# Input matrix loaded in 512 KB pieces, and the turned y in two buffers

## The diff under test

The loads of `w_in` are issued in four pieces of four of the sixteen k each (512 KB). In tiles 1 to 10 SyncE issues two of them per tile: one after the fetches of y, ahead of the send of u, and one after the sends of k. An odd tile m takes the first two pieces of unit (m+5)/2, the even tile after it the last two, so the four pieces of one unit are spread over two tiles. Unit 2 is divided in the same way ahead of the tiles. The product waits for all four pieces, on semaphores of their own. The turned y has two buffers that take turns, and `y_copy` waits for the send of two tiles before; the room comes from eight of the small vectors of the setup, which now share it.

```diff
@@ -139,12 +139,13 @@
         frac, whole = s5b(GT, C), s5b(GT, C)
         s_sb, t1, t2, zz = s5b(GT, C), s5b(GT, C), s5b(GT, C), s5b(GT, C)
         x_prev = s5b(GT, C + 1)
-        y_sb = s5b(GT, CR)
         y_ch = [s5b(N) for _ in range(4)]
         k_sb = [s5b(2, P) for _ in range(2)]
         diag, ones_a = s5b(3, R), s5b(P)
         yc_sb = diag.rearrange("p a r -> p (a r)")[:, 0:2 * P]
-        small = [s5b(NS) for _ in range(16)]
+        y_sb = [s5b(GT, CR) for _ in range(2)]
+        small = [y_sb[i // 8].rearrange("p g c -> p (g c)")[:, NS * (i % 4):NS * (i % 4) + NS] if i % 8 < 4
+                 else s5b(NS) for i in range(16)]
         gain_rows = s5b(P)
 
         nat = carver(REG3, CONST)
@@ -208,6 +209,7 @@
         s_cneg, s_rsrow = sem("c_negated"), sem("rs_row_done")
         s_cpar, s_uout, s_yout = sem("c_loaded"), sem("u_in_dram"), sem("y_in_dram")
         ring = [sem(f"ring_full{i}") for i in range(8)]
+        s_win = [sem(f"w_in_loaded{i}") for i in range(2)]
         s_gmoe = sem("moe_gains_loaded")
         s_const, s_x0, s_stat = (sem("constants_ready"),
                                                sem("x_prev_cleared"), sem("stat_set"))
@@ -304,7 +306,7 @@
         D_BANK = (2, 3, 4, 5)
 
 
-        BEFORE = [8, 8, 4, 4, 0, 0, 0, 0]
+        BEFORE = [4, 4, 4, 4, 0, 0, 0, 0]
 
         block = ctx.enter_context(nc.Block())
 
@@ -318,7 +320,8 @@
             sp.wait_ge(s_par, 16 * 2)
             sp.wait_ge(s_cpar, 16 * 2)
             for n in range(2):
-                sp.dma_start(in_slot(n), w_in[:, n]).then_inc(ring[n], 16)
+                for i in range(4):
+                    sp.dma_start(in_slot(n)[:, 4 * i:4 * i + 4], w_in[:, n, 4 * i:4 * i + 4]).then_inc(s_win[n], 16)
 
 
             def u_send(m, j):
@@ -341,7 +344,7 @@
 
                 sp.wait_ge(s_yev, m + 1)
                 need(sp, s_ych, (m - 1) * (16 * GT))
-                sp.dma_start(y_dram[j % 2], flat(y_sb)).then_inc(s_yout, 16)
+                sp.dma_start(y_dram[j % 2], flat(y_sb[j % 2])).then_inc(s_yout, 16)
 
             def y_fetch(m, j):
 
@@ -360,34 +363,39 @@
                     sp.dma_start(k_dram[j % 2][:, 2 * i:2 * i + 2, (L - 1) * H:],
                                  k_sb[j % 2][32 * i:32 * i + H]).then_inc(s_kout, 16)
 
-            def w_in_unit(n):
+            def w_in_part(n, i):
 
                 sp.wait_ge(s_u, 2 * n - 2)
-                sp.dma_start(in_slot(n % 2), one(w_in, n)).then_inc(ring[n % 2], 16)
+                sp.dma_start(in_slot(n % 2)[:, 4 * i:4 * i + 4], w_in[:, n, 4 * i:4 * i + 4]).then_inc(s_win[n % 2], 16)
 
             u_send(0, 0)
             u_fetch(0, 0)
             u_send(1, 1)
             u_fetch(1, 1)
-            w_in_unit(2)
+            w_in_part(2, 0)
+            w_in_part(2, 1)
             k_send(0, 0)
             u_send(2, 2)
             u_fetch(2, 2)
             k_send(1, 1)
+            w_in_part(2, 2)
+            w_in_part(2, 3)
 
             def tiles(it):
                 for j in range(4):
                     m = it * 4 + j
-                    if m % 2 == 1 and (m + 1) // 2 + 2 < KT // 2:
-                        w_in_unit((m + 1) // 2 + 2)
+                    n = (m + 5) // 2 if m % 2 == 1 else (m + 4) // 2
+                    part = (lambda i: w_in_part(n, i + 2 * (1 - m % 2))) if 0 < m < 12 and n < KT // 2 else (lambda i: None)
                     if m >= 1:
                         y_send(m - 1, j + 3)
                         y_fetch(m - 1, j + 3)
+                    part(0)
                     if m + 3 < KT:
                         u_send(m + 3, j + 3)
                         u_fetch(m + 3, j + 3)
                     if m + 2 < KT:
                         k_send(m + 2, j + 2)
+                    part(1)
                     if m == KT - 4:
 
                         sp.wait_ge(s_u, KT)
@@ -610,11 +618,11 @@
                 need(act, s_yt, m)
                 act.activation(yc_sb, bank[7][:, 0:2 * P], ACT.Copy).then_inc(s_yc, 1)
 
-            def y_copy(m):
+            def y_copy(m, j):
 
                 act.wait_ge(s_yt, m + 1)
-                need(act, s_yout, m * 16)
-                act.activation(y_sb.rearrange("p (i b) c -> p b i c", b=2),
+                need(act, s_yout, (m - 1) * 16)
+                act.activation(y_sb[j % 2].rearrange("p (i b) c -> p b i c", b=2),
                                bank[7][:, 2 * P:4 * P].rearrange("p (b i c) -> p b i c", b=2, i=4),
                                ACT.Copy).then_inc(s_yev, 1)
 
@@ -692,7 +700,7 @@
                 for j in range(4):
                     m = it * 4 + j
                     if not (isinstance(m, int) and m == 0):
-                        y_copy(m - 1)
+                        y_copy(m - 1, j + 3)
                     if not (last and j == 3):
                         sines(m + 1, j + 1)
                         s_copy(m + 1)
@@ -710,7 +718,7 @@
                         gt_copy(m + 2)
 
             runs(act, 4, tiles, 1)
-            y_copy(KT - 1)
+            y_copy(KT - 1, KT - 1)
 
             gelu(2)
             gelu(3)
@@ -828,7 +836,7 @@
 
             def u_product(m, j, s2, n, between=lambda k: None):
 
-                pe.wait_ge(ring[s2], n * 16)
+                pe.wait_ge(s_win[s2], n * 64)
                 need(pe, s_uev, m - 1)
                 for k in range(KT):
                     last = pe.matmul(bank[j % 2][:, 0:T], in_slot(s2)[:, k, P * (j % 2):P * (j % 2) + P],
```

## The program it belongs to

```python
def s5_mixer(h, w_in, a_re, a_im, log_dt, b_re, b_im, c_re, c_im, d_skip, w_glu):
    u = (h @ w_in).astype(F32).reshape(bsz, t_len, S5_GROUPS, S5_GROUP)
    ...
    # per group of 16 channels: x[t] = abar * x[t-1] + bbar @ u[t];  y[t] = Re(c @ x[t])
    y_meta, h_re, h_im = chunk_scan(u[:, :N_META], zeros, zeros)
    ...
    y = y + d_skip.astype(F32).reshape(S5_GROUPS, S5_GROUP) * u
    z = jax.nn.gelu(y.reshape(bsz, t_len, MIX_WIDTH))
    vg = z @ w_glu
    return vg[..., :D_MODEL] * jax.nn.sigmoid(vg[..., D_MODEL:])

# the layer
h = h + s5_mixer(rms_norm(h, norm_mix), ...)
h = h + hier_moe(rms_norm(h, norm_ffn), ...)    # 32 experts, top 2 of one group
```

## Where the time went without the edit

| | before |
|---|---|
| time, median of 3 runs | 1586.41 us (1585.56 to 1597.07) |
| profiled execution: its own time / span in the trace | 1592.55 us / 1590.8 us |
| TensorE matmul busy | 1448.2 us (91%) |
| VectorE / ScalarE / GpSimd busy | 436.8 / 225.8 / 87.3 us |
| mean granted TensorE clock | 0.97 |
| chain that ended last: PE / DMA / SyncE's queue | 50% / 35% / 10% |
| y to DRAM, share of that chain | 6% |
| issues of the y fetches, of the u fetches | 3%, 3% |
| load of `w_in`: transfers, size, median to landing | 8, 2048 KB, 12.0 us |
| y to DRAM | 128 KB |
| u to DRAM: transfers, size, median to landing | 16, 136 KB, 1.9 us |

### Profiler output for the unedited kernel

One profiled execution on the slowest core, in us unless ns is written; L12 is line 12 of the kernel. 1 busy time (PEld: TensorE's weight loads), 2 busy tenths in 40 slices (PEclk: granted clock), 3 DMA queues, 4 the chain that ended last, 5 costly groups with the idle time before them and its releaser, 6 DMA issues.

```text
span 1590.8 us, 20286 instructions
## 1 busy us (share of the span) xinstructions
PE 1448.2 (91%) x8065; PEld 886.9 (56%) x8065; DVE 436.8 (27%) x819; ACT 225.8 (14%) x502; POOL 87.3 (5%) x172
## 2 busy tenths in 40 slices
PE   5897677958999999999999999999999999997996
PEld 3686565747888887445444444454454454452542
DVE  5885556720100003111111111122121121120212
ACT  5442222311000001100000000000000000000004
POOL 3032222210000000000000000000000000000000
PEclk9998888979999999999999999999999999998998
DMA  8255545466493533989999999999999999999993
GB/s 220 69 121 109 109 114 110 68 154 144 158 371 106 188 129 149 380 376 428 426 422 429 424 425 429 426 424 429 427 424 428 426 425 427 427 424 424 396 377 125
DMA packets 140743, 479.85 MB, mean 302 GB/s; under 512 B 49328, under 2 KB 104672, under 8 KB 107264
## 3 DMA queue, kind: packets, MB, share of 16 engines
q1 hardware_dynamic: 135280, 468.41, 75.7%
q0 software_dynamic: 4448, 9.56, 3.0%
q10 hardware_dynamic: 960, 1.15, 0.3%
HBM read 471.48 MB, written 7.59 MB: 301 GB/s over the span
## 4 chain that ended last, share of the span: by engine, by line
PE 50%; DMA 35%; SPq 10%; DVE 3%; issue 2%; ACT 0%; DVEq 0%; POOLq 0%; POOL 0%; ACTq 0%
DMA arena<-in_moe_w_down 25%; PE bank L1104 17%; PE bank L1130 13%; PE bank L1017 12%; DMA y_dram<-arena 6%; SPq L350 3%; SPq L335 3%; DMA u_dram<-arena 2%; SPq L360 1%; PE bank L1060 1%; PE bank L834 1%; DVE arena L1237 1%; PE bank L1075 1%; PE bank L1183 1%; DMA arena<-in_meta_tokens 1%
## 5 line engine op out<-in xcount | busy, mean ns | idle before, releaser
L1104 PE MATMUL bank<-arena 128*64 128x512 f32 x2048 | 449.0, 595 | 9.6 <-issue 8.0
L1104 PEld LDWEIGHTS bank<-arena 128*64 128x64 f32 x2048 | 148.7, 137 | 294.6 <-issue 292.7
L1017 PE MATMUL bank<-arena 128*128 128x256 f32 x1024 | 226.8, 383 | 0.0
L1130 PE MATMUL bank<-arena 128*64 128x512 f32 x960 | 209.3, 594 | 17.4 <-DMA arena<-in_moe_w_down 17.4
L1017 PEld LDWEIGHTS bank<-arena 128*128 128x128 f32 x1024 | 195.1, 192 | 26.4
L1641 DVE TENSOR_TENSOR arena<-arena,bank 128x512 f32<-128x512 f32 x120 | 82.5, 688 | 447.0 <-PE bank L1075 447.0
L834 PE MATMUL bank<-arena 128*128 128x272 f32 x512 | 152.4, 420 | 1.6 <-DVE arena L1357 1.6
L1130 PEld LDWEIGHTS bank<-arena 128*64 128x64 f32 x960 | 70.4, 137 | 145.9 <-issue 145.6
L1060 PE MATMUL bank<-arena 128*128 128x128 f32 x1024 | 119.7, 275 | 0.0
L1060 PEld LDWEIGHTS bank<-arena 128*128 128x128 f32 x1024 | 116.9, 192 | 0.8 <-issue 0.8
L1075 PE MATMUL bank<-arena 128*128 128x256 f32 x480 | 115.9, 392 | 0.0
(11 more groups left out here) (193 smaller groups left out, 867.5 us busy)
## 6 DMA issues: line engine op xcount, KB each, us to landing
arena<-in_moe_w_gate SPq DMA_DIRECT2D x64, 2048.0 KB, 18.9
arena<-in_moe_w_up SPq DMA_DIRECT2D x64, 2048.0 KB, 23.4
arena<-in_moe_w_down SPq DMA_DIRECT2D x64, 2048.0 KB, 26.0
arena<-in_s_w_glu SPq DMA_DIRECT2D x16, 2048.0 KB, 13.4
arena<-in_s_w_in SPq DMA_DIRECT2D x8, 2048.0 KB, 12.0
arena<-k_dram POOLq DMA_DIRECT2D x128, 64.0 KB, 4.3
u_dram<-arena SPq DMA_DIRECT2D x16, 136.0 KB, 1.9
arena<-u_dram SPq DMA_DIRECT2D x128, 17.0 KB, 1.9
```

What stands on the lines that cost most here:

```text
L1017: last = pe.matmul(bank[2 * (j % 2) + half][:, 0:N], in_slot(s2 + half)[:, k, P * (j % 2):P * (j % 2) + P], zT[:, k, :], start=(k == 0), s ...
L1104: last = pe.matmul(bank[j % 2][SL * i:SL * i + SL, :], xg[:, KT // 2 * half + k, SL * (j % 2):SL * (j % 2) + SL], gu_slot((2 * g + i) % 8) ...
L1130: last = pe.matmul(bank[4 + c % 2][SL * i:SL * i + SL, :], hid[i][:, f, :], dn_slot(u % 8)[:, f % 2, 512 * c:512 * c + 512], start=(f == 0 ...
```

## Expected

It took SyncE's chain of issues and waits to bound the sixteen tiles; five loaded pairs at 44 against 39.8 us add 21 us, later stages unchanged, giving 1607 us, 8 in 10 between 1586 and 1625.

## Timing with the edit

The kernel now needs 1.2% more time.

The changed kernel takes 1610.61 us (median, 1609.47 to 1612.43) against 1590.47 us for the kernel before (now the median of four runs), a ratio of 1.0125 with a 95% interval of 1.0079 to 1.0171: about 20 us slower.

A forecast was written before the change was run, and what follows sets the result against it.

The forecast's parts named there:

- What bounds the stage: In the sixteen state-space tiles, SyncE's chain of small transfers and waits sets the pace; TensorE does not bound them.
- The second y buffer: In the sixteen tiles, a second buffer for y frees ScalarE and TensorE but not SyncE; no size given.
- Lateness: In the odd tile, the last piece lands 4.5 us in; y is sent near 6.5 us, u near 16.
- late tile: Tile directly after a load's last piece: about 24 us; with its partner of about 20, a pair of 44 against 39.8.
- The price of a piece: In SyncE's queue, each of four pieces holds a transfer back 2.8 us; three more issues cost 0.42 us each.
- the tile without lateness: The other tile of a pair that carries a load, put at about 20 us.
- The sum: Over the sixteen tiles, five pairs with loads add 21 us together; later stages stay as they are.

## Review

### Why the prediction was right, and which of its terms were off

The main cause of the loss is that the last piece of each load comes too late: it is issued directly ahead of the odd tile in which SyncE sends the y and the u that TensorE makes only after that piece, and TensorE stood idle for 81.5 us waiting for these loads. With nothing changed but the pieces one tile earlier the kernel took 1577.6 us (1.0% under the kernel before), where the changed kernel took 1610.6 us. With whole loads and no pieces, but issued just as late, it took 1641.9 us (ratio 1.0305).

- **What bounds the stage.** The forecast said that SyncE's one chain of issues and waits sets the pace of the tiles and that TensorE does not. Right: TensorE waited 60.8 us for whole loads issued one tile later, and the time stayed at that of the kernel before (ratio 0.9998). With the loads issued two tiles later TensorE waited 109.0 us; its lead over SyncE was used up, and the kernel took 49 us more than the kernel before.
- **The second y buffer** was said to free ScalarE and TensorE but not SyncE. Right: alone it gave a ratio of 0.999, and taking it out of the changed kernel left that at 1612.8 us.
- **Lateness.** The forecast had the last piece land 4.5 us into the odd tile, y sent near 6.5 us and u near 16 us. In tile 5 of the changed kernel's trace the piece lands 3.4 us after its issue, y is sent after 6.6 us and u after 17.4 us. The order of events is the forecast one. That y is on time is partly luck: the piece was 1.1 us early, and the first four matmul records took 1.1 us more than in the tile that the forecast had read (2.18 against 1.08 us). The price of lateness was too low: a pair cost 43.8 us against 37.2 us with the same pieces a tile earlier, 6.6 us, where the forecast's late tile of 24 us against a partner of 20 left 4. One part not counted is the clock: after its wait TensorE runs at the granted clock 0.50 for 6 us, and u is copied 14.0 us after the product's start (187.31 to 201.27), where the forecast had taken 11.3 us from a tile of the kernel before that ran at 1.00 (240.54 to 251.82).
- **The price of a piece** is the term that was off on the other side. The whole load had held the y transfer back 11.1 us, and the forecast took a quarter of that, 2.8 us, for each of four pieces, and 0.42 us for each of three more issues. Added to a pair without loads (32.2 us, twice 16.1) this gives 44.7 us for a pair that is in time; the 20 us that the forecast gave the tile without lateness, 40 us for a pair, are less than its own prices and are not worked out in it. Both are too high: with the pieces a tile earlier a pair took 37.2 us, against 39.7 with a whole load. Behind a piece y took 3.3 to 3.9 us there in tiles 5 to 8, not 4.6, and u took 3.8 to 4.0 us, which is what u took in a tile without any load (4.00 us at 305.33 in the kernel before). In that tile the fetches of k can still be under way beside u: GpSimd issues them from 300.70 to 304.95. With the early pieces u is sent 3.5 us after the last of them is issued (205.80 to 209.34) and waits for the piece instead. That the one wait replaces the other is read from these times; no run took the fetches of k away.
- **The sum.** The forecast counted five pairs of +4.2 us, 21 us in all. The product with `w_glu` behind the tiles starts 20.9 us later. It is made up otherwise: -1.2 us up to tile 3 (139.74 against 140.95), +14.8 us over the four pairs from tile 3 to tile 11 (to 312.77 against 299.15), and +7.3 us from tile 11 on, whose y and u come late once more, since the last piece of all is issued directly ahead of it. The total came out at 1610.6 us against the forecast 1607. A pair was forecast at 44 us and took 43.8, but of the two terms in it the pair in time was 2.8 us too high (40 against 37.2) and lateness 2.6 us too low (4 against 6.6), and they nearly cancelled. So the mechanism was right, but the closeness of the sum is in part luck, and the forecast did not see that the same pieces issued in time would gain 1%.

The waits of SyncE behind its own load rest on the order in one queue. The Trainium skill says in "DMA: Bandwidth & Descriptors", section "Queues, rings and completion order", that each DMA engine consumes the descriptors of one ring in order. The traces agree for whole loads: the y transfer took 12.87 us behind 2 MB and 1.75 us with nothing in front.

### What to carry to other kernels

When a load is cut up and spread between the small transfers of its queue, count back from the moment at which its consumer's result is sent, not from the start of the consumer: the last piece must leave early enough that load, product, copy and send still fit. A wait of a fast engine for a load is harmless as long as that engine is ahead of the queue that sets the pace: 60.8 us of such waits cost nothing here. Once the lead is gone the waits lengthen the kernel (109.0 us of them cost 49 us), and here TensorE also started its product at half clock after them. Spreading was worth 1%, but only with the same pieces one tile earlier, and whether it needs the second y buffer was not tested.

### What the runs showed of the hardware

- A 512 KB piece ahead of a 128 KB send mostly cost less than a quarter of what 2 MB cost: with the pieces a tile earlier the send of y took 3.3 to 4.1 us in tiles 4 to 10, though 6.4 us in tile 3, against 12.87 us behind the whole load and 1.75 us alone. That is 1.6 to 2.3 us more than alone, where a quarter of the whole load's 11.1 us is 2.8. A piece had landed 3.8 us after its issue (median), the whole load 12.0 us.
- Four DMAs of 512 KB issued one behind the other cost the same as one of 2 MB (both 0.999 of the kernel before): their issues of 0.42 to 0.51 us lie over the transfer.
- While TensorE waited for a piece its granted clock fell to 0.50 (178 to 187 us; TensorE had been idle since 171.7) and stayed there for the first 6 us of the product. Over the whole kernel the matmul busy time is 1448.2 us in both: the matmuls of u took 9.2 us longer (161.6 against 152.4), and smaller products took as much less (the y product, at L923 after and L915 before, took 18.2 against 23.0 us between 60 and 400 us). The kernel before has stretches at 0.50 too, as from 193 to 201 us.
